# The first weight load of each later expert moves from SyncE's DMA queue to ScalarE's

**Profiler page.** How to read it: one execution, slowest core, us unless ns; L and a number is a source line. 1 busy time by engine, 2 the same in 40 slices (tenths; PEclk the granted TensorE clock), 3 DMA queues, 4 the chain that set the end, 5 groups by cost and what they waited for, 6 DMA issues and landing times.

```text
span 1188.5 us, 16711 instructions
## 1 busy us (share of the span) xinstructions
PE 1073.6 (90%) x6915; PEld 764.5 (64%) x6915; DVE 354.4 (30%) x769; ACT 232.3 (20%) x444; POOL 129.1 (11%) x142
## 2 busy tenths in 40 slices
PE   7999999999999999999999958999898777877776
PEld 6888888787888888878865544444444444444442
DVE  3993305924232332221444431000100000000003
ACT  4103021025222322250022111111111111111114
POOL 2113401002001000000000001111111111111000
PEclk9999999999999999999999969999999999999999
DMA  6671266334556564456628299999999999999995
GB/s 228 241 264 58 89 224 231 132 112 153 201 184 235 186 220 146 187 199 250 265 74 345 85 382 395 418 418 416 414 419 418 419 423 419 423 423 422 417 411 190
DMA packets 50922, 330.89 MB, mean 278 GB/s; under 512 B 9052, under 2 KB 12204, under 8 KB 38176
## 3 DMA queue, kind: packets, MB, share of 16 engines
q1 hardware_dynamic: 33760, 257.66, 53.9%
q0 software_dynamic: 13888, 60.17, 14.9%
q10 hardware_dynamic: 3200, 12.02, 2.6%
HBM read 319.77 MB, written 62.11 MB: 321 GB/s over the span
## 4 chain that ended last, share of the span: by engine, by line
PE 69%; DMA 25%; ACT 3%; DVE 2%; issue 1%; SPq 1%; POOLq 0%; ACTq 0%; DVEq 0%
DMA arena<-in_w 20%; PE bank L872 14%; PE bank L695 14%; PE bank L1200 10%; PE bank L1229 5%; PE bank L1057 5%; PE bank L1048 4%; DMA arena<-in_w_stream 2%; PE bank L968 2%; PE bank L708 1%; PE bank L787 1%; PE bank L861 1%; PE bank L887 1%; PE bank L908 1%; PE bank L1181 1%
## 5 line engine op out<-in xcount | busy, mean ns | idle before, releaser
L1200 PE MATMUL bank<-arena 128*64 128x256 f32 x2048 | 244.2, 392 | 32.0 <-DMA arena<-in_w 30.3
L1200 PEld LDWEIGHTS bank<-arena 128*64 128x64 f32 x2048 | 149.3, 135 | 135.8 <-issue 32.5
L872 PE MATMUL bank<-arena 128*128 128x260 f32 x768 | 173.1, 384 | 0.0
L695 PE MATMUL bank<-arena 128*128 128x260 f32 x768 | 170.1, 383 | 1.5 <-DMA arena<-in_w_stream 0.7
L695 PEld LDWEIGHTS bank<-arena 128*128 128x128 f32 x768 | 145.4, 190 | 24.6 <-DMA arena<-in_w_stream 1.2
L872 PEld LDWEIGHTS bank<-arena 128*128 128x128 f32 x768 | 144.1, 190 | 22.4 <-issue 1.2
L1229 PE MATMUL bank<-arena 128*64 128x512 f32 x512 | 116.9, 598 | 27.2 <-DVE arena L2071 26.5
L2065 DVE TENSOR_TENSOR arena<-arena,bank 128x256 f32<-128x256 f32 x32 | 13.5, 421 | 390.8 <-ACT arena L1534 390.8
L1229 PEld LDWEIGHTS bank<-arena 128*64 128x64 f32 x512 | 34.1, 136 | 87.9 <-issue 54.6
L1550 ACT ACTIVATE arena<-bank,arena 64x512 f32<-64x512 f32 x62 | 42.3, 683 | 176.0 <-PE bank L1229 175.6
L648 POOL DMA_INDIRECT y_dram<-arena,scatter_rows x31 | 44.3, 1430 | 295.5 <-ACT arena L1550 282.0
(11 more groups left out here) (340 smaller groups left out, 1077.3 us busy)
## 6 DMA issues: line engine op xcount, KB each, us to landing
arena<-in_w SPq DMA_DIRECT2D x91, 2048.0 KB, 43.6
arena<-in_w_stream SPq DMA_DIRECT2D x56, 512.0 KB, 3.5
out_sample_swa_k<-in_cache_swa_k POOLq DMA_DIRECT2D x8, 2047.0 KB, 10.1
out_sample_swa_v<-in_cache_swa_v POOLq DMA_DIRECT2D x8, 2047.0 KB, 10.2
arena<-in_w SPq DMA_DIRECT2D x20, 512.0 KB, 6.5
arena<-in_cache_mem_v SPq DMA_DIRECT2D x8, 512.0 KB, 5.7
arena<-in_w_o SPq DMA_DIRECT2D x2, 2048.0 KB, 15.6
out_sample_swa_k<-in_cache_swa_k POOLq DMA_DIRECT2D x8, 511.0 KB, 6.2
```

The lines of the kernel that those rows point to most:

```text
L695: last = pe.matmul(bank[:, 2 * u + h, 0:HALF], ring[u][:, k, :], x[:, k, h * HALF:(h + 1) * HALF], start=k == 0, stop=k == KT - 1)
L872: last = pe.matmul(bank[:, h, 0:HALF], ring[n % 2][:, k, :], xn[:, k, h * HALF:(h + 1) * HALF], start=k == 0, stop=k == KT - 1)
L1200: last = pe.matmul(bank[64 * q:64 * q + CAP, 2 + u, part * FE // 2:(part + 1) * FE // 2], xgT[e // 2 % 2][:, k, 64 * u:64 * u + CAP], w[:, ...
```

**Old kernel.**

| | before |
|---|---|
| median of 3 runs | 1189.03 us (1187.97 to 1190.55) |
| the profiled execution's own time | 1190.05 us |
| its span, first to last instruction | 1188.5 us |
| TensorE busy with matmuls | 1073.6 us (90%) |
| ScalarE busy | 232.3 us (20%) |
| DMA: moved in all, mean rate | 330.89 MB, 278 GB/s |
| SyncE's queue: bytes, share of 16 engines | 257.66 MB, 53.9% |
| ScalarE's queue: bytes, share of 16 engines | 12.02 MB, 2.6% |

**Task.**

```python
hn = rmsnorm(h, lw['norm2']).reshape(bsz * seq, D_MODEL)
h = h + hier_moe(hn, lw['w_grp'], lw['b_grp'], lw['w_exp'], lw['b_exp'],
                 lw['w1'], lw['w3'], lw['w2']).reshape(bsz, seq, D_MODEL)
...
def expert_block(args):
    xb, e = args
    return (jax.nn.silu(xb @ w1[e]) * (xb @ w3[e])) @ w2[e]
```

**Patch.** Behind the eviction of expert e's output, ScalarE itself issues part 0 of expert e + 4 (for e = 0 to 27) on its own DMA queue. SyncE leaves out these loads, together with the waits that stood ahead of them, and issues parts 1 and 2. Loads 10 and 11 and all earlier ones stay as they were, and so do the buffers and the semaphores on which TensorE waits.

```diff
+FAR_LOAD = 4
...
             for n in range(NHOME, NLOAD):
+                if n >= 3 * FAR_LOAD and n % 3 == 0:
+                    continue
                 wait_release(n // 3, n % 3)
...
                         last = act.activation(y_sb[v][:, q * 512:(q + 1) * 512], bank[half, 6 + u, :], ACT.Copy,
                                               scale=slot_gate[half, e:e + 1])
                     last.then_inc(s["yc"], 1)
+                    n = e + FAR_LOAD
+                    if not late and n < NE:
+                        c = home(n, 0)[0]
+                        act.dma_start(up_w[c], t["w1"][n].rearrange("(p k) f -> p k f", p=P)).then_inc(wld[c], 16)
```

**After the run.** Slower: a run takes 0.71% more time than it did.

The changed kernel takes 1197.94 us (median of 9 runs, 1194.47 to 1202.52) against 1189.3 us before (median of 9 runs): 8.6 us more, a ratio of 1.0071 with a 95% interval of 1.0052 to 1.0091. The profiled execution's span is 1196.4 us against 1188.5 us.

A forecast was written before the change was run, and what follows sets the result against it. The prediction took the kernel to be bound by the weight stream where the change acts. A scatter 7.5 us later, less some 2 us, made about 5.5 us slower: 1194.5 us, range 1187 to 1199.

The forecast's parts named there:

- The stream bounds the stage, and the change removes no byte: From 740 us to the last weights: DMA engines always busy at about 420 GB/s, 15 us an expert against 13.1 of TensorE.
- ScalarE has room for the issues: On ScalarE: it can issue the 28 loads; its evictions, some 1.4 us later than the matmul, cost the stream nothing.
- A load alone on its queue gets about half of the rate and lands in 10 us: Each moved load: about half the rate, landing in 10 us, three experts before it is needed, at the next loads' expense.
- Expert 28's third load lands near 1132, when expert 31's first is already in and six loads are left, 30 us: At the stream's end: that landing falls near 1132, with six loads, 30 us, left and the stream ending near 1162.
- TensorE then runs at its own pace, 13.1 us an expert: After expert 28's last multiplication: two more experts at 13.1 us each put expert 30's end at 1162.
- Expert 28's last multiplication ends at 1136, and expert 30's work 7.5 us later than before: TensorE at the end: expert 28 ends at 1136, expert 30 at 1162 where it was 1154.6, so the scatter moves 7.5 us.
- The scatter behind expert 30 opens the chain to the end, and takes back 2 us of the 7.5: After expert 30: the scatter moves by 7.5 us, less some 2 us because it no longer shares the engines with weights.
- The rival, that two queues keep the engines fuller: Over the stream's 420 us: 2% more rate takes 8 us, time ends near 1186; chance of faster 0.13.

**Why the prediction was right in direction and range, and where it missed.**

The prediction was 1194.5 us (1187 to 1199), slower; measured were 1197.94 us.

The main cause of the 8.6 us is the order of the last loads. ScalarE's queue is served beside SyncE's, so the first loads of experts 28 to 31 overtake those that are needed sooner. The stream ends when it did, but the loads left at its end come two to an expert, faster than TensorE can use them: the third loads of experts 29 and 30 landed 10.4 us apart, and an expert is 12.96 us of TensorE's work. So this work is left over behind the stream: TensorE ended the last expert 11 us after the last weights had landed, and 2.7 us after them before. With only the first loads of experts 28 to 31 on ScalarE the kernel took 1196.91 us, nearly the whole loss; with the last eight experts in order again and the other 20 loads still on ScalarE it took 1190.5 us; both stand against 1188.7 us before. Of the 7.9 us by which the profiled spans differ, some 1.6 belong to slower additions at the end, an estimate worked out below.

- *The stream bounds the stage, and the change removes no byte.* Right: both kernels move 418 GB/s from 740 to 1160 us, with the engines always busy.
- *ScalarE has room for the issues.* Right: an issue takes 0.33 us, 28 times, and ScalarE still idles some 5.9 us ahead of each SiLU. The issue does not even come behind the evictions: it starts with the first of the two (1075.89 against 1075.88 us).
- *A load alone on its queue gets about half of the rate and lands in 10 us.* The half was right, the landing too early: one such load moved its 2.10 MB from 1079 to 1089 us with 48.9% of the engines' time, beside 46.9% for SyncE's queue, but it had been issued at 1075.89 us and landed 14.2 us after that (median of the 28: 15.0 us). The 3 us ahead of the first byte and the 1 us behind the last were left out. The Trainium skill's page "DMA: Bandwidth & Descriptors", section "Queues, rings and completion order", says that each engine takes its queues in turn, a packet at a time; this trace agrees, with nearly equal shares for the two queues.
- *Expert 28's third load lands near 1132, when expert 31's first is already in and six loads are left, 30 us.* The time came out (1131.9 us), in part by luck. Expert 31's first load landed 2.8 us later, at 1134.7 us, and the last weights at 1165.1 us and not at 1162, so that 33 us were left and not 30.
- *TensorE then runs at its own pace, 13.1 us an expert.* Right: 12.96 us.
- *Expert 28's last multiplication ends at 1136, and expert 30's work 7.5 us later than before.* The first ended at 1137.3, as it took 5.35 us and not 3.65: TensorE had idled 3.14 us ahead of it, and the granted clock in that stretch fell to 0.57. Expert 30's end then moved by 8.6 us. With TensorE kept busy in this wait the multiplication took 3.65 us, but the kernel took 1197.99 us all the same.
- *The scatter behind expert 30 opens the chain to the end, and takes back 2 us of the 7.5.* The sizes came near: from the scatter's issue to the start of the read-back 10.2 us passed before (1156.94 to 1167.16) and 7.4 us after (1165.60 to 1173.01), so the read-back started 5.9 us later, beside the 5.5 us of the forecast. The step that failed is that this chain alone decides the end, and that nothing was put down for the additions. TensorE has to add expert 31's own rows first, and their last multiplication ended 7.5 us later (1168.7 to 1176.2; that this is the number forecast for expert 30 is chance). Before, this addition was done early, and TensorE waited 2.05 us for the read-back rows. After, TensorE stood idle 2.69 us ahead of it and not 1.81, and it took 2.55 us in place of 1.99. The read-back rows for its next addition landed at 1180.8 us, and TensorE took them up 0.6 us later, at 1181.34 (1174.54 before); that addition took 3.06 us in place of 1.98. So the loss is 6.8 us up to its start and 1.1 us in it, together the 7.9 us by which the profiled spans differ.
- *The rival, that two queues keep the engines fuller.* It fell: 418 GB/s with either.

The slower additions are a matter of the clock. These are the windows of the kernel after around them; before, the granted clock was 1.00 all through the same work:

```profile
1180.00:1182.00 2.00, 2.00 (x5) 0.51 (x3) 1.70 (x2) 0.62 (x1) 0.00 (x0) 0.54 0.12 35
1182.00:1184.00 2.00, 2.00 (x4) 0.67 (x2) 0.74 (x1) 1.97 (x4) 0.00 (x0) 0.61 0.02 4
```

With the durations of before (1.99 and 1.98 us) the two additions would have ended some 1.6 us earlier, an estimate from these rows. The first addition was slower still in the two other kernels with the loss (3.68 us with four loads moved, 3.78 us with TensorE kept busy in expert 28's wait, at a granted clock down to 0.50), and took 1.99 us in the two kernels without it (one load moved, and the last eight experts in order). No run kept TensorE busy at this place, so it is not shown what the clock costs there.

Open: the 1.8 us that remain with the last eight experts in order (interval 0.04 to 0.4%) have no shown cause. With one overtaking load the kernel took 1190.76 us, whose interval holds 1.0; expert 30's last multiplication was then 3.2 us late, and 0.7 us of that reached the first addition of read-back rows. Why TensorE idled 0.9 us longer ahead of the last additions is not shown either.

**What to carry to other kernels.**

Where a stream of weights fills the DMA engines, as here, a second queue adds no rate (418 GB/s with either); it changes the order, and what comes early takes the place of what is needed next. In the middle that cost little here (1.8 us for 20 loads), since the consumer waits for the same bytes either way, but at the end of the stream the work left behind it grows: so look at which loads remain when the last wait ends, and how much work each brings. A saving on one chain counts only up to the next chain that ends beside it, here the one through expert 31's own rows, which ended 0.6 us behind the read-back that the forecast had followed.

**What the runs showed of the hardware.**

Two queues with equal loads were served equally: while one load of 2.10 MB moved on ScalarE's queue, from 1079 to 1089 us, it got 48.9% of the engines' time and SyncE's full queue 46.9%. A landing time is more than bytes over rate: of the 14.2 us from the issue of that load to its landing some 3 passed before its first byte and 1 behind its last. So a window that starts at the issue shows too small a share for it.

Here waiting cost clock where it came in lumps. Before, TensorE's waits for weights were at most 2.1 us (30.3 us in 28 waits of `up`) and the granted clock stayed at 1.00 from 740 to 1160 us; after, they were up to 5.4 us (39.0 us in 9), and the clock averaged 0.95, with the engine at the lower of its two levels (1.2 GHz) after such a wait. The windows of the kernel after around expert 28's wait:

```profile
1128.00:1132.00 4.00, 0.86 (x7) 0.57 (x5) 1.85 (x4) 0.00 (x0) 0.00 (x0) 1.00 1.02 407
1132.00:1136.00 4.00, 4.00 (x12) 1.53 (x14) 0.00 (x0) 0.00 (x0) 0.00 (x0) 0.57 1.01 430
1136.00:1140.00 4.00, 4.00 (x34) 2.57 (x31) 0.00 (x0) 1.36 (x2) 0.37 (x1) 1.00 0.99 422
```

The busy time of `down` rose by 17 us in all for it (109.6 us to 126.5 us), and yet with 20 of the moved loads in place the kernel took 1190.5 us: while the stream was the limit, a slower multiplication mostly took the place of the next wait.
